# Memory attention of the sample rows: padded queries and probabilities held in the array, and norm sums placed beside the projections

### What does this kernel compute?

```python
D_MODEL = 1024; SEQ = 256; DEC_BATCH = 8; DEC_SEQ = 4
MEM_LEN = 256; XA_HEADS = 4; XA_DH = 256
N_EXPERTS = 32; TOP_K = 4
...
def rms_norm(x, g, eps=1e-6):
    xf = x.astype(jnp.float32)
    y = xf * lax.rsqrt(jnp.mean(xf * xf, axis=-1, keepdims=True) + eps)
    return (y * g.astype(jnp.float32)).astype(x.dtype)
...
def cross_attn(h, mk, mv, xa_q, xa_o):
    bsz, t_len, _ = h.shape
    q = (h @ xa_q).reshape(bsz, t_len, XA_HEADS, XA_DH)
    s = jnp.einsum("bthd,bmhd->bhtm", q, mk.astype(h.dtype)).astype(jnp.float32) * (XA_DH ** -0.5)
    p = jax.nn.softmax(s, axis=-1).astype(h.dtype)
    o = jnp.einsum("bhtm,bmhd->bthd", p, mv.astype(h.dtype)).reshape(bsz, t_len, XA_HEADS * XA_DH)
    return o @ xa_o
...
        x = x + y                                                     # mixer, ends with @ w_out
        x = x + cross_attn(rms_norm(x, norm_xa[l]), mk, mv, xa_q[l], xa_o[l])
        x = x + moe(rms_norm(x, norm_ffn[l]), ...)
```

### What was edited?

The sample queries are copied into zero-padded blocks (`xq_pad`, 32 columns for each sequence, 4 of them filled), which become the stationary operand; the turned keys move, 256 columns at a time. The four heads write to the four groups of 32 partitions of one bank, summed over all sequences, so that the scores come out as rows of (head, sequence, position). The probabilities are padded likewise (`pT_pad`) and the values move in float32; the result is turned back by two transposes. The bfloat16 parts of values and probabilities are gone. In the units, the transposes of the probabilities and the divisions stand at another place. GpSimd clears the padded blocks ahead. The squares for two norms (`norm_xa`, `norm_ffn`) are made chunk by chunk as the projection in front of them leaves its banks, and their sums stand between the projection's products, two jobs behind.

```diff
--- before.py
+++ after.py
...
@@ -391,8 +392,9 @@
 
         kT_b = at(14848, 2 * KC * ML).rearrange("p (i c m) -> p i c m", i=2, c=KC)
 
-        pT_hi, pT_lo = half(1344, 2, P), half(1472, 2, P)
-        v_lo = [half(2048 + 1024 * i, 2 * D) for i in range(2)]
+        xq_pad = at(2048, NB, KC, NS)
+        pT_pad = at(4096, 2 * NB, XH * NS).rearrange("p (m b) n -> p m b n", m=2)
+        xo_rows = at(6144, ML)
 
 
         tok_hi, tok_lo = half(0, TT, D), half(1536, TT, D)
@@ -543,12 +545,25 @@
                               start=(k == 0), stop=(k == KC - 1))
                 last.then_inc(proj_done, 1)
 
-            def project(job, name, rhs):
+            def sum_square(k):
+
+                pe.wait_ge(sq_made, sq[0] + 1)
+                mm(bank[6][:, 0:T], ones[:, :], SC[:, sq[0] % 2, 0:T],
+                   start=(k == 0), stop=(k == KC - 1)).then_inc(sq_used, 1)
+                sq[0] += 1
+
+            def project(job, name, rhs, sums=False):
 
                 for p_ in range(4):
                     piece(NP[name, p_])
                     for half in range(2):
-                        project_half(job + 2 * p_ + half, NP[name, p_], half, rhs)
+                        n = 2 * p_ + half
+                        project_half(job + n, NP[name, p_], half, rhs)
+                        if sums and n >= 2:
+                            sum_square(n - 2)
+                if sums:
+                    sum_square(KC - 2)
+                    sum_square(KC - 1)
 
             jobs, dones, mark = [0], [0], [0]
 
@@ -865,8 +880,7 @@
                 if JOB[key] >= jobs[0] - 2:
                     fill_left(pe, key)
             job_left(pe, J_OUT - 4), job_left(pe, J_OUT - 3), job_left(pe, J_OUT - 2), job_left(pe, J_OUT - 1)
-            project(J_OUT, "w_out", lambda k: gate_a[:, k, :])
-            sum_squares(6)
+            project(J_OUT, "w_out", lambda k: gate_a[:, k, :], sums=True)
             pe.wait_ge(norm_made, 4)
             project(J_XQ, "xa_q", lambda k: hT[:, k, :])
             for j in range(J_XQ + 4, J_XQ + 8):
@@ -881,14 +895,17 @@
                               mem_kT[:, XC * h + c, :], start=(c == 0), stop=(c == XC - 1))
                 last.then_inc(scores_done, 1)
 
-            def attend(u):
-                h, t = u // 2, u % 2
+            def turn_probs(u):
+
                 pe.wait_ge(probs_made, u + 1)
                 if u >= 2:
                     pe.wait_ge(pt_made, u - 1)
                 for m in range(2):
                     last = tp(bank[2 + u % 2][:, P * m:P * (m + 1)], probs[:, u % 2, P * m:P * (m + 1)], ident[:, :])
                 last.then_inc(pt_done, 1)
+
+            def attend(u):
+                h = u // 2
                 pe.wait_ge(pt_made, u + 1)
                 for c in range(XC):
                     for m in range(2):
@@ -904,57 +921,59 @@
                     for half in range(2):
                         turn([(wide(NP["cache_mem_k", b])[:, t, P * (4 * half + i):P * (4 * half + i + 1)], P) for i in range(4)])
 
+            def rows_of(h):
+
+                return bank[6][NS * h:NS * (h + 1), 0:ML]
+
             def sample_scores(b):
 
+                if b == 0:
+                    pe.wait_ge(xq_pad_made, 1)
                 pe.wait_ge(tr_free[0], TR_KEYS // 2 + 2 * (b + 1))
                 pe.wait_ge(tr_free[1], TR_KEYS // 2 + 2 * (b + 1))
+                for c in range(XC):
+                    for h in range(XH):
+                        last = mm(rows_of(h), xq_pad[:, b, XC * h + c, :], kT_b[:, b % 2, XC * h + c, :],
+                                  start=(b == 0 and c == 0), stop=(b == NB - 1 and c == XC - 1), skip_group_check=True)
+                last.then_inc(s_scores, 1)
+
+            def sample_values(b):
+
+                n = NP["cache_mem_v", b]
+                piece(n)
                 for m in range(2):
                     for h in range(XH):
-                        for c in range(XC):
-                            col = P * m + 16 * b + DT * h
-                            last = mm(bank[6][:, col:col + DT], kT_b[:, b % 2, XC * h + c, P * m:P * (m + 1)],
-                                      xq[:, XC * h + c, SEQ + DT * b:SEQ + DT * (b + 1)],
-                                      start=(c == 0), stop=(c == XC - 1))
-                last.then_inc(s_scores, 1)
+                        last = mm(rows_of(h), pT_pad[:, m, b, NS * h:NS * (h + 1)], wide(n)[:, m, ML * h:ML * (h + 1)],
+                                  start=(b == 0 and m == 0), stop=(b == NB - 1 and m == 1), skip_group_check=True)
+                last.then_inc(v_used, 1)
 
 
             NU = 2 * XH
-            assert NU == NB
-            for u in range(NU + 1):
-                if u < NU:
-                    scores(u)
-                    turn_keys(u)
+            assert NU == NB and XC * P == ML and XH * NS == P
+            for u in range(NU):
+                scores(u)
                 if u:
+                    turn_probs(u - 1)
+                turn_keys(u)
+                if u:
+                    attend(u - 1)
                     sample_scores(u - 1)
-                    attend(u - 1)
-            pe.wait_ge(sT_made, 1)
+            sample_scores(NB - 1)
+            turn_probs(NU - 1)
+            attend(NU - 1)
+            pe.wait_ge(probs_made, NU + 1)
             for m in range(2):
                 last = tp(bank[7][:, P * m:P * (m + 1)], probs[:, 0, P * m:P * (m + 1)], ident[:, :])
-            last.then_inc(scores_done, 1)
-            pe.wait_ge(probs_made, NU + 1)
-            for m in range(2):
-                last = tp(bank[6][:, P * m:P * (m + 1)], probs[:, 1, P * m:P * (m + 1)], ident[:, :])
             last.then_inc(pt_done, 1)
             pe.wait_ge(pt_made, NU + 1)
             for b in range(NB):
-                n = NP["cache_mem_v", b]
-                piece(n)
-                pe.wait_ge(v_lo_made, b + 1)
-                for c in range(KC):
-                    for m in range(2):
-                        out = bank[5][:, NS * c + DT * b:NS * c + DT * (b + 1)]
-                        v_ = slice(D * m + P * c, D * m + P * (c + 1))
-                        v_hi = high(ring[:, SLOT[n], v_])
-                        p_hi, p_lo = [p_[:, m, 16 * b + DT * (c // XC):16 * b + DT * (c // XC + 1)] for p_ in (pT_hi, pT_lo)]
-                        mm(out, v_hi, p_hi, start=(m == 0), stop=False)
-                        mm(out, v_hi, p_lo, start=False, stop=False)
-                        mm(out, v_lo[b % 2][:, v_], p_hi, start=False, stop=False)
-                        last = mm(out, v_lo[b % 2][:, v_], p_lo, start=False, stop=(m == 1))
-                last.then_inc(v_used, 1)
+                sample_values(b)
+            pe.wait_ge(xo_rows_made, 1)
+            for c in range(XC):
+                last = tp(bank[7][:, P * c:P * (c + 1)], xo_rows[:, P * c:P * (c + 1)], ident[:, :])
+            last.then_inc(xo_turned, 1)
             pe.wait_ge(xo_made, NU + 1)
-            project(J_XO, "xa_o", lambda k: xo[:, k, :])
-
-            sum_squares(6)
+            project(J_XO, "xa_o", lambda k: xo[:, k, :], sums=True)
             pe.wait_ge(norm_made, 5)
             for t in range(TT):
                 for hf in range(2):
@@ -1291,6 +1310,9 @@
                     spread(h + 1)
             states_out(H - 1)
 
+            pool.wait_ge(proj_done, J_OUT)
+            own(pool.memset(xq_pad, 0.0))
+            own(pool.memset(pT_pad, 0.0), pad_clear)
             pool.wait_ge(proj_done, J_XO + 8)
             for j in range(3):
                 pool.dma_start(b1_f[E * j:E * (j + 1), :], d["moe_b1"][0]).then_inc(ld_b1, 16)
@@ -1564,10 +1586,13 @@
             l2_take_root(H)
             fill(last=True)
 
-            for j in range(J_OUT + 4, J_OUT + 8):
-                job_left(act, j)
-            squares(lambda k: xT[:, k, :])
-            take_root()
+            def squares_of_rows(job):
+
+                for k in range(KC):
+                    job_left(act, job + k)
+                    squares(lambda _: xT[:, k, :], 1)
+                take_root()
+            squares_of_rows(J_OUT)
             for c in range(KC):
                 j = J_XQ + c
                 job_ready(act, j)
@@ -1592,20 +1617,18 @@
                     act.wait_ge(xo_done, u)
                     A(xo[:, XC * h:XC * h + XC, P * t:P * (t + 1)],
                       bank[v % 2][:, ML:2 * ML].rearrange("p (c n) -> p c n", c=XC), ACT.Copy).then_inc(xo_made, 1)
-            act.wait_ge(s_scores, NB)
-            A(probs[:, 0, :], bank[6][:, 0:ML], ACT.Copy).then_inc(sT_made, 1)
             u = 2 * XH
             act.wait_ge(max_made, u + 1)
-            own(A(probs[:, 1, :], bank[7][:, 0:ML], ACT.Exp, bias=stat[:, u:u + 1], scale=sc,
+            own(A(probs[:, 0, :], bank[6][:, 0:ML], ACT.Exp, bias=stat[:, u:u + 1], scale=sc,
                   accum_out=stat[:, 16 + u:17 + u]), exp_made)
             act.dma_start(b2_rows, d["moe_b2"][0]).then_inc(ld_b2, 16)
```

(84 more changed lines are left out.)

### What does the profiler show before the change?

One profiled execution on the slowest core, in us unless ns is written; L12 is line 12 of the kernel. 1 busy time (PEld: TensorE's weight loads), 2 busy tenths in 40 slices (PEclk: granted clock), 3 DMA queues, 4 the chain that ended last, 5 costly groups with the idle time before them and its releaser, 6 DMA issues.

```text
span 1989.7 us, 27634 instructions
## 1 busy us (share of the span) xinstructions
PE 1763.9 (89%) x10243; PEld 1033.2 (52%) x10244; DVE 798.3 (40%) x1834; ACT 287.5 (14%) x663; POOL 170.7 (9%) x224
## 2 busy tenths in 40 slices
PE   5998998999999989978379999999998899899986
PEld 4766777778877667766333333333333333333332
DVE  2565789886543311241723222223322323322323
ACT  1332122222231001101000010001001001000001
POOL 2000124542110000001400000000000000000000
PEclk8997999999999898658579999999999999999998
DMA  7771763643332524236059999999999999999993
GB/s 174 151 114 37 97 98 67 103 94 111 101 119 86 190 94 139 85 129 230 0 220 403 417 418 418 417 419 418 417 419 417 417 420 417 417 419 417 418 419 147
DMA packets 146220, 501.86 MB, mean 252 GB/s; under 512 B 10641, under 2 KB 72498, under 8 KB 113216
## 3 DMA queue, kind: packets, MB, share of 16 engines
q1 hardware_dynamic: 138432, 482.37, 67.3%
q0 software_dynamic: 2704, 9.70, 1.7%
q10 hardware_dynamic: 5011, 8.79, 1.4%
HBM read 492.25 MB, written 9.43 MB: 252 GB/s over the span
## 4 chain that ended last, share of the span: by engine, by line
PE 23%; DMA 12%; SPq 9%; DVE 4%; issue 1%; ACT 1%; DVEq 0%
DMA ring<-in_moe_w 12%; PE bank L1022 11%; PE bank L1038 8%; SPq L1165 5%; SPq L1168 4%; DVE arena L2151 1%; DVE arena L2147 1%; DVE arena L2149 1%; DVE arena L2148 1%; PE bank L1063 1%; PE bank L1029 1%; ACT arena L1644 1%; PE bank L1064 1%; PE bank L1014 0%; PE bank L995 0%
## 5 line engine op out<-in xcount | busy, mean ns | idle before, releaser
L1022 PE MATMUL bank<-ring,arena 128*64 128x512 f32 x2048 | 474.8, 602 | 14.3 <-DMA ring<-in_moe_w 10.1
L1022 PEld LDWEIGHTS bank<-ring,arena 128*64 128x64 f32 x2048 | 140.2, 137 | 291.1 <-issue 218.8
L1038 PE MATMUL bank<-ring,arena 128*64 128x512 f32 x1024 | 248.3, 641 | 24.3 <-ACT arena L1644 24.3
L2196 DVE TENSOR_TENSOR xT<-xT,bank 128x288 f32<-128x288 f32 x256 | 99.0, 450 | 294.4 <-PE bank L1064 294.4
L588 PE MATMUL bank<-hT,ring 128*128 128x288 f32 x640 | 176.0, 418 | 0.4 <-ACT arena L1450 0.4
L1038 PEld LDWEIGHTS bank<-ring,arena 128*64 128x64 f32 x1024 | 78.0, 146 | 174.1 <-issue 171.3
L542 PE MATMUL bank<-hT,ring 128*128 128x288 f32 x512 | 135.5, 424 | 13.8 <-DVE hT L1692 13.8
L2192 DVE SCALAR_TENSOR_TENSOR arena<-bank,arena 128x512 bf16<-128x512 f32 x32 | 24.0, 751 | 292.7 <-ACT arena L1630 292.7
L588 PEld LDWEIGHTS bank<-hT,ring 128*128 128x128 f32 x640 | 117.6, 194 | 31.1 <-issue 4.4
L1792 DVE SCALAR_TENSOR_TENSOR ring<-arena,prm,ring 128x256 f32<-128x256 f32 x240 | 127.8, 595 | 1.1
L542 PEld LDWEIGHTS bank<-hT,ring 128*128 128x128 f32 x512 | 99.7, 198 | 48.7 <-DVE hT L1692 14.3
(11 more groups left out here) (361 smaller groups left out, 2131.7 us busy)
## 6 DMA issues: line engine op xcount, KB each, us to landing
ring<-in_moe_w SPq DMA_DIRECT2D x384, 1024.0 KB, 20.9
ring<-in_w_in SPq DMA_DIRECT2D x32, 1024.0 KB, 10.4
ring<-in_xa_kv SPq DMA_DIRECT2D x8, 1024.0 KB, 5.6
ring<-in_cache_mem_k SPq DMA_DIRECT2D x8, 1024.0 KB, 4.8
ring<-in_cache_mem_v SPq DMA_DIRECT2D x8, 1024.0 KB, 5.0
ring<-in_state_gdn POOLq DMA_DIRECT2D x8, 512.0 KB, 5.2
out_state_s<-ring POOLq DMA_DIRECT2D x8, 512.0 KB, 4.2
ring<-in_conf_pw SPq DMA_DIRECT2D x4, 1024.0 KB, 5.4
```

The source lines that it names most:

```text
L1022: last = mm(half_of(1 + q // 2, q % 2), x[:, k, :], ring[:, w_slot(k), 512 * q:512 * (q + 1)], start=False, stop=(k == KC - 1), skip_group ...
L1038: last = mm(half_of(b, n), act_T[:, f % 4, CAP * (f // 4):CAP * (f // 4 + 1)], ring[:, w_slot(KC + i), o:o + 512], start=(f == 0), stop=(f ...
L2196: tt(xT[:, c, :], xT[:, c, :], bank[SCATTER[c % 4]][:, 0:T], ALU.add).then_inc(scat_add, 1)
```

### How long did it take before?

| | |
|---|---|
| time, median of 3 runs | 1995.62 us (1993.2 to 1996.15) |
| the profiled execution | 1991.38 us, its span 1989.7 us |
| first unit of memory attention, first expert product | near 768 us, 1012.79 us |
| granted TensorE clock over the span | 0.917 |

### Did it help?

Faster: a run takes 4.2% less time than it did.

The changed kernel took 1907.79 us (median of 4 runs, 1906.19 to 1909.0), the kernel before 1994.41 us on the same occasions (4 runs, 1985.31 to 1996.15). The ratio is 0.9578 with an interval of 0.9558 to 0.9598. The forecast was 1943 us with a range down to 1920: the direction was right, the gain was 84 us between the two profiled runs (86.6 us between the medians) and not 52.

A forecast was written before the change was run, and what follows sets the result against it. Everything from 767 us to expert 0's start near 1013 us was taken as on the path, with the weight stream following. Gains of 30 + 8 + 4 + 12 less 2 for padding made 52 us: 1943 us, range 1920 to 1966.

The forecast's parts named there:

- the fifth: Memory attention: each of 8 units, repeating every 13.64 us, gets 2.8 us shorter plus perhaps 1 us of waits: 30 us.
- The end follows the start of expert 0: Tail: expert weights stream without a gap at about 418 GB/s, so the end moves one for one with expert 0's start.
- Norm sums beside the projections: Behind two projections: VectorE's 5.89 us wait becomes about 1.5 us, less five sums moved in; 2 us net, twice, 4 us.
- The norm ahead of GpSimd's casts of the expert biases: Second norm: nearly all eight operations, 22.46 us, run before the casts; gain 18 us, 6 given back by the routing.
- The value products: After the units: ScalarE is held 22.9 us; 64 products make 16.5 us, gaining 6 us, or 8 with a better clock.
- The units: Memory attention: sample scores as eight 256-column products save 2.8 us a unit, the order perhaps 1 us; 8 units, 30 us.
- Padding: Copies into the zero-padded blocks: a cost of 2 us.
- The way to slower: Memory attention: column groups don't overlap, 128 products cost 132 us against 62, time about 2050 us; slower given chance 0.04.
- the sign that the forecast took for overlap: Expert products, two column groups: 2048 products of 602 ns in 474.8 us busy were read as showing that groups overlap.

### Why was the prediction right in four terms and too small in the fifth?

The time fell from 1994.41 to 1907.79 us, where a fall of 52 us was forecast. The main cause is in the 8 units of the memory attention, where the sample scores were products of only four moving columns: they took 4.94 us of a unit of 13.64 us themselves, and TensorE was granted 0.62 of its full clock around them, so mostly the lower of its two levels (1.2 and 2.4 GHz). As products of 256 columns on four column groups they take 1.07 us, the clock stays at 1.00, and with the new order a unit takes 6.00 us. From the first prompt scores to the first value product that is 51.9 us in place of 111.0, which is 59.0 of the 84.4 us between the two traces.

- **The end follows the start of expert 0: right.** In both traces the weights of the experts then stream at about 418 GB/s. From the product that gathers expert 0's rows to the end it was 984.6 us before and 985.6 us after.

- **Norm sums beside the projections, forecast 4 us: right.** VectorE's wait behind the last residual, put at 1.5 us, went from 5.89 to 1.39. At w_out, the mixer's output projection, from its first product to the norm's first operation, 40.7 us became 38.6. At the output projection of the attention 43.4 became 38.6: 2 us by the same sums, and about 2.7 us because that projection, 31.3 us long at the full clock, no longer begins at the lower one.

- **The norm ahead of GpSimd's casts of the expert biases, forecast 18 us with 6 given back: right.** The second norm began 0.66 us behind the first cast and now begins 3.81 us ahead of it. Its eight operations went from 22.46 to 3.52 us (18.9 us with the step to the next transpose), and the routing got 7.1 us longer. That the casts do it is shown by a run in which they alone were held until the norm was made: 3.52 us for the norm, and routing operations of 1.69 and 4.09 us in place of 0.26. The Trainium skill says in "SBUF — State Buffer", section "Who interferes with whom", that a VectorE instruction with two inputs in SBUF contends with a GpSimd instruction that reads SBUF, and that this contention is an exclusive lock. The trace agrees for the tensor operations: 1.83 and 4.10 us on VectorE beside 1.88 and 4.05 us on GpSimd.

- **The value products, forecast 8 us: nearly right in size.** From the first of them to the first product of the output projection it was 20.9 us, and is 10.2: 10.6 us. The 64 products were priced at 16.5 us from a duration at the lower clock, with 2 us more allowed for a better one, and took 8.80.

- **The units, forecast 30 us less 2 for padding: wrong, 59.0 us.** The step that failed priced a unit by the durations of the trace before, at 9.8 us. It took 2.8 us off the 13.64 for the sample scores and 1 us for waits, and left every other product at its old length, so that the clock stood in the sum at nothing. But those lengths were taken where the granted clock was 0.62, and the clock hung on the products that the change replaces: the prompt scores went from 2.07 to 1.13 us untouched. With the old order kept and only the wide products put in, a unit took 7.37 us at a clock of 1.00. With the old order and 14 of the 16 four-column products left out it also took 7.37 us, in most units at 1.00. With all 16 an old unit would take about 9.76 us at the full clock, an estimate: where the old products ran at that clock, it was 3.50 us from their start to the step behind them, and 1.11 us where only two were left. So of the 7.64 us that a unit lost about 3.9 are the clock's, 2.4 the products' and 1.4 the order's (7.37 to 6.00). The forecast had the last two at 2.8 and 1, right in their sum but in part by luck, for its 2.8 is a difference of lengths at the low clock, and the first not at all. In the units 55.2 us were gained, 27 more than the 28 forecast; the first of the eight ran mostly at the full clock before, and 3.9 us in each of the other seven are about these 27. The other 3.8 us lie behind the units, where the change drops the turning of the sample scores, which the forecast left out.

- **Padding, forecast 2 us of cost: none seen.** From the first prompt scores to the first row maximum it was 1.21 us before and 1.20 after. The copies of the probabilities, 0.87 us just ahead of the values, stand where the two operations that made their bfloat16 parts took 0.88.

- **The way to slower did not come about.** It was that the column groups don't overlap, with 128 products at 1.03 us, 132 us in place of 62. The four groups do share the array: eight products of 256 columns take 1.07 us, two with the full width 1.03 to 1.13 us. So four groups come to about 4 times. The Trainium skill, in "TensorE: Matmul & The Clock Gate", section "Measured speedup vs the span model", gives 2.38 times for three column groups; no run here has three. The price of this rival was a duration at the low clock as well: at the full clock, 128 products at about 0.52 us (half of 1.03) would have been some 66 us without any overlap, an estimate. And the sign that the forecast took for overlap, 2048 records of 602 ns in 474.8 us busy, is a weak one, for products of all 128 columns show it too (512 records of 424 ns in 135.5 us on the page before).

The two parts don't simply add. With the four-column products kept, the new order alone took 1964.6 us, where the kernel before took 1986.06 beside it: the clock was between 0.65 and 0.89 in most of the units, and that stretch was 25.9 us shorter, where behind the wide products the order gives 8.9. Some of the 25.9 may be the clock's own swing, for with the units unchanged the stretch also took 104.0 and 107.5 us in other runs. How the order lifts the clock, which property of the old products lowers it, and why it still dipped twice with the products nearly gone, stays open.

### What carries over to other kernels?

Before you price a change in a stretch, read its granted clock: where it is low, TensorE's durations there can be nearly twice their length at the other level (2.07 and 1.13 us here), and if the change replaces what the clock fell behind, the whole stretch gets shorter and not only the instructions that are edited. A small operand can go into the stationary place, padded and in column groups, with the long operand moving: here eight such products took 1.07 us where 16 with four moving columns took 3.63 at the full clock. And where a short chain shares its moment with another engine's work on the same memory, try moving either by a few microseconds, but look where the collision goes next: here 4.5 us of moving took 18.9 us off the norm, and 7.1 came back in the routing.

### What was not expected of the hardware?

- TensorE was busy in 12.8 of 14 us, with no wait above 0.6 us on the way, and was granted 0.62 of its clock. In the last sample scores before, at a granted clock of 0.50, the 16 products took 6.83 us, and 3.63 at 1.00. In another run of the same units (that with the norm sums alone) the clock of such stretches lay between 0.62 and 0.87, falling and rising again by itself. The times scatter more with it: on the same occasions the kernel before ran between 1985.31 and 1996.15 us, the changed one between 1906.19 and 1909.0, each in 4 runs. That the clock's swing is the reason was not shown.
- The routing's slowed operations match GpSimd's instructions one to one in the changed kernel (1.83 and 1.88, 4.10 and 4.05, 1.87 and 1.88 us), also for a copy with one input in SBUF; the reduction that followed took 0.25 us.
